# A split-token up projection in the last feed-forward part, with GpSimd making some low halves

**Trace summary.** The page is one execution under the profiler, slowest core; times in us unless marked ns, Lnnn a source line. Parts: engine busy times, 40 slices in busy tenths (PEclk is TensorE's granted clock), DMA queues, the critical chain, the costliest instruction groups (busy, mean ns, idle before and its releaser), DMA issues.

```text
span 481.9 us, 9007 instructions; the slowest of 8 cores (478.9 to 481.9 us)
## 1 busy us (share of the span) xinstructions
PE 463.4 (96%) x3638; PEld 439.6 (91%) x3638; DVE 228.3 (47%) x676; ACT 164.0 (34%) x368; POOL 38.2 (8%) x79
## 2 busy tenths in 40 slices
PE   1999999999999999999999999999999999999997
PEld 1999997776798999999999999999999999999996
DVE  2279877777422422332233412445251565656553
ACT  4349443654242311111111331311232434434341
POOL 4000000000103930000000200000041000000000
PEclk9999999999999999999999999999999999999999
DMA  7899520412099999999999999999898699940001
GB/s 222 253 333 333 201 110 22 147 56 88 0 292 324 340 340 341 346 343 341 318 339 339 351 346 342 345 326 354 271 297 279 235 311 322 339 173 1 1 2 44
DMA packets 18042, 117.71 MB, mean 244 GB/s; under 512 B 2128, under 2 KB 2384, under 8 KB 4688
## 3 DMA queue, kind: packets, MB, share of 16 engines
q1 hardware_dynamic: 17280, 115.49, 71.2%
q10 hardware_dynamic: 720, 1.64, 1.1%
HBM read 116.59 MB, written 0.52 MB: 243 GB/s over the span
## 4 chain that ended last, share of the span: by engine, by line
PE 89%; DVE 4%; ACT 3%; DMA 2%; issue 1%; SPq 0%; DVEq 0%
PE ps L498 48%; PE ps L503 17%; PE ps L751 8%; PE ps L840 6%; PE ps L715 3%; DMA ring<-wstream 2%; DVE acc L1188 1%; PE ps L588 1%; PE ps L700 1%; PE ps L611 1%; PE ps L805 1%; PE ps L622 1%; DVE wl L1149 0%; DVE hn L1333 0%; ACT wh L903 0%
## 5 line engine op out<-in xcount | busy, mean ns | idle before, releaser
L498 PE MATMUL ps<-hn,ring 128*128 128x130 f32 (+2 forms) x1920 | 226.1, 275 | 1.5 <-issue 0.9
L498 PEld LDWEIGHTS ps<-hn,ring 128*128 128x128 f32 x1920 | 221.7, 191 | 4.0 <-issue 1.2
L1084 ACT ACTIVATE tC<-tG,par 128x132 f32<-128x132 f32 (+1 forms) x44 | 21.8, 497 | 120.5 <-DVE tG L1347 120.4
L1346 DVE TENSOR_TENSOR tG<-ps,rstdN 128x130 f32<-128x130 f32 (+1 forms) x44 | 12.9, 293 | 77.2 <-PE ps L498 77.1
L751 PE MATMUL ps<-hid,ring 128*128 128x130 f32 x352 | 42.8, 275 | 0.9 <-DVE hid L1377 0.9
L751 PEld LDWEIGHTS ps<-hid,ring 128*128 128x128 f32 x352 | 41.0, 191 | 1.1 <-issue 1.1
L1188 DVE SCALAR_TENSOR_TENSOR acc<-a,par,acc 128x132 f32<-128x132 f32 x120 | 33.7, 350 | 0.3 <-ACT acc L928 0.3
L498 PE MATMUL ps<-hf,ring 128*128 128x162 f32 (+1 forms) x128 | 20.3, 323 | 10.8 <-DMA ring<-wstream 10.8
L467 POOL TENSOR_TENSOR ssum<-ssum,sq 128x130 f32<-128x130 f32 (+1 forms) x21 | 13.3, 635 | 209.8 <-ACT sq L1067 209.0
L498 PEld LDWEIGHTS ps<-hf,ring 128*128 128x128 f32 x128 | 19.8, 214 | 10.8 <-DMA ring<-wstream 10.8
L840 PE MATMUL ps<-u,ring 128*128 128x130 f32 x256 | 28.8, 275 | 0.0
(11 more groups left out here) (197 smaller groups left out, 566.0 us busy)
## 6 DMA issues: line engine op xcount, KB each, us to landing
ring<-wstream SPq DMA_DIRECT2D x102, 1024.0 KB, 17.4
xr<-xo SPq DMA_DIRECT2D x4, 608.0 KB, 13.8
bm<-bias ACTq DMA_DIRECT2D x5, 320.0 KB, 3.1
ringk<-wstream SPq DMA_DIRECT2D x1, 1024.0 KB, 19.1
ringv<-wstream SPq DMA_DIRECT2D x1, 1024.0 KB, 21.7
bm<-bias SPq DMA_DIRECT2D x3, 320.0 KB, 19.1
xgg<-xg SPq DMA_DIRECT2D x1, 652.0 KB, 5.3
wspr<-wsp SPq DMA_DIRECT2D x1, 512.0 KB, 3.5
```

Of the source, the lines that this page charges most:

```text
L498: mm = pe.matmul(out, weights(n, half, k), src[:, k, c0:c1], start=k == 0, stop=k == KB - 1)
L1084: act.activation(tC[:, b % 2, 0:n + 2], tG[:, b % 2, 2:n + 4], ACT.Identity, scale=col(dw + 2), bias=col(dw + 3)).then_inc(g_tap2, 1)
```

**Starting point.**

| what | before |
| --- | --- |
| time, median of 3 | 483.45 us |
| the profiled execution: time, span of its slowest core | 483.66 us, 481.9 us |
| PE busy | 463.4 us (96%) |
| PEld busy | 439.6 us (91%) |
| DVE busy | 228.3 us (47%) |
| ACT busy | 164.0 us (34%) |
| POOL busy | 38.2 us (8%) |
| granted TensorE clock, all slices | 0.9 or more |
| ACT, high half of a 128x1024 tile (L1121), mean | 1.04 us |
| DVE, scaling of an up block (L1489), mean | 0.29 us |
| ACT, result half out of PSUM, 512 columns (L1142) | 0.60 us |
| DMA packets | 18042, 117.71 MB |

**Reference program.**

```python
def conv_ffn(h, w_gate, w_up, dw_w, dw_b, w_down):
    g = causal_dwconv(h @ w_gate, dw_w, dw_b)          # 3 taps along the positions
    return (jax.nn.silu(g) * (h @ w_up)) @ w_down
# x = x + conv_ffn(rms_norm(x, g), ...); D_MODEL 1024, D_FF 2816, all float32
```

**Modification.** In the last feed-forward part the up projection is worked like the down projection: the normed tokens are split once (`uh`, `ul`) and stand, the up weights are split and move in three passes. An up group covers 4 blocks (512 columns; the last one 2 blocks, 256 columns) in 4 (2) tiles, one tile a block from block 1 on and all of group 0 behind gate 0. Its result has tokens on the partitions: ScalarE takes it out with the root as a scale by token (`rtok`), and TensorE turns it back, 128 columns at a time, into a bank that the multiplication reads. The scaling of up by VectorE goes. Up and down tiles alternate in the four split slots; the down projection lags by 4 blocks where it lagged by 2. The low halves of the down tiles of odd blocks are made by GpSimd, all others by VectorE. The weight pairs are laid out anew (two gates, two up tiles or two down tiles); their number stays 33.

```diff
 
-LAG = 2
-
-LAST = []
-for b in range(FB + LAG):
-    if b < FB:
-        LAST.append(("g", b))
-    if b >= LAG and (b - LAG) % 2 == 0:
-        LAST.append(("d", (b - LAG) // 2))
+
+GROUPS, LAG = (FB + 3) // 4, 4
+UPS = range(1, FB - 3)
+
+def group_size(j):
+    return min(4, FB - 4 * j)
+
+def up_tile(b):
+    return 1 + (b - 1) // 4, (b - 1) % 4
+
+LAST, USED = [("g", 0), ("u", 0, 0), ("u", 0, 1)], [("u", 0, t) for t in range(4)]
+for b in range(1, FB + LAG):
+    if b in UPS:
+        j, t = up_tile(b)
+        if t % 2 == 0:
+            LAST.append(("u", j, t // 2))
+        USED.append(("u", j, t))
+    if b < FB and b % 2 == 0:
+        LAST.append(("g", b // 2))
+    if b >= LAG:
+        if (b - LAG) % 2 == 0:
+            LAST.append(("d", (b - LAG) // 2))
+        USED.append(("d", b - LAG))
 LAST_PAIR = {what: P_FFN1 + i for i, what in enumerate(LAST)}
 NPAIRS = P_FFN1 + len(LAST)
+USE = {what: i for i, what in enumerate(USED)}
+SPLIT_PAIR = [(LAST_PAIR[(*what[:-1], what[-1] // 2)], what[-1] % 2) for what in USED]
 
 LAST_SLOTS = 4
-
-def split_at(b):
-    i = b - LAG - 1 + LAST_SLOTS
-    return i if LAST_SLOTS <= i < FB else None
+HIGH_AT = {0: (4, 5), 1: (6, 7), 2: (8, 9), 3: (10,)}
+HIGH_AT.update({b: (2 * b + 3, 2 * b + 4) for b in range(4, FB - 3)})
+HIGH_AT.update({b: (b + FB,) for b in range(FB - 3, FB)})
+LOW_AT = {0: (4, 5), 1: (6,), 2: (7, 8), 3: (9, 10), 4: (11,)}
+LOW_AT.update({b: (2 * b + 2, 2 * b + 3) for b in range(5, FB - 2)})
+LOW_AT.update({b: (b + FB,) for b in range(FB - 2, FB)})
+assert sorted(sum(HIGH_AT.values(), ())) == sorted(sum(LOW_AT.values(), ())) == list(range(LAST_SLOTS, len(USED)))
+
+POOL_LOW = [USE["d", b] for b in range(1, FB, 2)]
+LOW_AT = {b: tuple(i for i in at_ if i not in POOL_LOW) for b, at_ in LOW_AT.items()}
+
+def low_count(i):
+    return sum(1 for n in range(i + 1) if (n in POOL_LOW) == (i in POOL_LOW))
+
+TURN_AT_BLOCK = {1: 0, 4: 1, 8: 2, 12: 3, 16: 4, 19: 5}
 
...
         tC = at("tC", r_f + 8 * (MIX + 4), [P, 2, MIX])
         tU = at("tU", r_f + 16 * (MIX + 4), [P, 2, OUT])
         hid = at("hid", r_f + 24 * (MIX + 4), [P, 2, OUT])
+        hidl = at("hidl", r_f + 16 * (MIX + 4), [P, 4, P], F32R)
+        assert 4 * 4 * P <= 16 * (MIX + 4)
         r_g = r_f + 32 * (MIX + 4)
         vm = at("vm", r_g, [P, GB, OUT])
         u = at("u", r_g + 4 * GB * OUT, [P, GB, OUT])
...
         r_split1 = (r_g, r_g + 8 * GB * OUT, r_g + 12 * GB * OUT, r_k)
         wh1 = [at(f"wh1_{i}", o, [P, 1024], F32R) for i, o in enumerate(r_split1)]
         wl1 = [at(f"wl1_{i}", o + 4096, [P, 1024], F32R) for i, o in enumerate(r_split1)]
-        hidl = at("hidl", r_g + 4 * GB * OUT + 4096, [P, 4, P], F32R)
+        uh = at("uh", r_g + 4 * GB * OUT, [P, KB, P], F32R)
+        ul = at("ul", r_g + 4 * GB * OUT + 4096, [P, KB, P], F32R)
         result = at("result", r_g + 4 * GB * OUT, [P, D])
+        ut = at("ut", r_k + 8192, [P, 2, HALF])
 
         PAIR = 8192
...
                     before = max(i for i in range(n) if SLOT[i] == SLOT[n])
                     what = LAST[before - P_FFN1] if before >= P_FFN1 else None
                     if what and what[0] == "g":
-                        sp.wait_ge(f_used, 2 * what[1] + 2)
+                        sp.wait_ge(f_gate, 2 * what[1] + 2)
                     elif what:
-                        sp.wait_ge(f_lo, 2 * what[1] + 2)
+                        for half in range(2):
+                            sp.wait_ge(*low_sem(USE[(*what[:-1], 2 * what[-1] + half)]))
                     elif T_K // 2 <= before < T_OUT // 2:
                         sp.wait_ge(w_lo, 2 * (before - T_K // 2) + 2)
                     else:
...
             for n in (2, 3):
                 for m in range(KB):
                     norm_sum(n, m)
+
+            for i in POOL_LOW:
+                pair, half = SPLIT_PAIR[i]
+                pool.wait_ge(f_hi, i + 1)
+                pool.tensor_tensor(wl1[i % LAST_SLOTS][:], ring[SLOT[pair]][:, half * 1024:(half + 1) * 1024],
+                                   wh1[i % LAST_SLOTS][:].bitcast(F32), ALU.subtract).then_inc(f_lop, 1)
 
         @block.tensor
         def _(pe):
...
                     mm.then_inc(w_used, 1)
 
             def last_gate(b):
-                pair = LAST_PAIR["g", b]
+                pair = LAST_PAIR["g", b // 2]
                 landed(pair)
                 if b >= 2:
                     pe.wait_ge(g_ext, FB + b - 1)
                 else:
                     pe.wait_ge(x_add, 2 * KB + 3)
-                plain(pair, 0, bank(b % 2, 0, OUT), hn, 2, MIX,
-                      (lambda k: pe.wait_ge(hn_done, 2 * KB + k + 1)) if b == 0 else None).then_inc(f_used, 1)
-                if b >= 2:
-                    pe.wait_ge(up_out, FB + b - 1)
-                plain(pair, 1, bank(2 + b % 2, 0, P), hn, 4, MIX).then_inc(f_used, 1)
+                plain(pair, b % 2, bank(b % 2, 0, OUT), hn, 2, MIX,
+                      (lambda k: pe.wait_ge(hn_done, 2 * KB + k + 1)) if b == 0 else None).then_inc(f_gate, 1)
 
             def residual():
                 for m in range(KB):
                     pe.matmul(bank(5 + m // 4, m % 4 * P, (m % 4 + 1) * P), x[:, m, 4:MIX], ident[:], start=m % 4 == 0, stop=False)
 
+            def token_roots():
+                pe.wait_ge(st_exp, 5)
+                pe.matmul(bank(7, 0, 1), rstdN[:, 4:MIX], ident[:, 0:1], start=True, stop=True).then_inc(rt_done, 1)
+
             def split_ready(i):
-                pe.wait_ge(f_lo, i + 1)
+                pe.wait_ge(*low_sem(i))
                 return wh1[i % LAST_SLOTS], wl1[i % LAST_SLOTS]
+
+            def last_up(j, t):
+                if t == 0:
+                    if j == 0:
+                        pe.wait_ge(ul_done, 1)
+                    elif j >= 2:
+                        pe.wait_ge(ut_done, j - 1)
+                n = P * group_size(j)
+                per = 1024 // n
+                w = split_ready(USE["u", j, t])
+                for kk in range(per):
+                    k, ks = per * t + kk, slice(kk * n, (kk + 1) * n)
+                    mm = passes(bank(up_bank(j), 0, n), (uh[:, k, :], ul[:, k, :]), (w[0][:, ks], w[1][:, ks]), k == 0, k == KB - 1)
+                mm.then_inc(f_used, 1)
+
+            def last_turn(j):
+                pe.wait_ge(ut_done, j + 1)
+                if j == 1:
+                    pe.wait_ge(rt_in, 1)
+                elif j >= 2:
+                    pe.wait_ge(f_hid, 4 * (j - 1))
+                for i in range(group_size(j)):
+                    mm = pe.transpose(bank(turned_bank(j), i * P, (i + 1) * P), ut[:, j % 2, i * P:(i + 1) * P], ident[:])
+                mm.then_inc(ut_turn, 1)
 
             def last_down(b, half, w):
                 ks = slice(half * HALF, (half + 1) * HALF)
                 return passes(bank(5 + half), (hidh[:, b % 4, :], hidl[:, b % 4, :]), (w[0][:, ks], w[1][:, ks]), False, b == FB - 1)
 
+            def down_whole(b):
+                w = split_ready(USE["d", b])
+                pe.wait_ge(f_hidl, b + 1)
+                for half in range(2):
+                    mm = last_down(b, half, w)
+                mm.then_inc(f_used, 1)
+
             for b in range(FB):
+                if b in UPS:
+                    last_up(*up_tile(b))
+                if b == 1:
+                    last_turn(0)
                 last_gate(b)
                 if b == 0:
                     norm_stats(3)
                     residual()
+                    for t in range(4):
+                        last_up(0, t)
+                    token_roots()
                 if b >= LAG:
-                    w = split_ready(b - LAG)
-                    pe.wait_ge(f_hidl, b - LAG + 1)
-                    for half in range(2):
-                        mm = last_down(b - LAG, half, w)
-                    mm.then_inc(f_dused, 1)
-
+                    down_whole(b - LAG)
+                if b > 1 and b in TURN_AT_BLOCK:
+                    last_turn(TURN_AT_BLOCK[b])
+
+            down_whole(FB - LAG)
             for half in range(2):
-                for b in range(FB - LAG, FB):
-                    w = split_ready(b)
+                for b in range(FB - LAG + 1, FB):
+                    w = split_ready(USE["d", b])
                     pe.wait_ge(f_hidl, b + 1)
                     mm = last_down(b, half, w)
                     if half:
-                        mm.then_inc(f_dused, 1)
+                        mm.then_inc(f_used, 1)
                     elif b == FB - 1:
                         mm.then_inc(f_down, 1)
 
...
                 act.activation(u[:, b, :], u[:, b, :], ACT.Gelu_apprx_tanh).then_inc(u_gelu, 1)
             act.preload_act_table_set(ROOTS)
             def last_split(i):
-                pair = LAST_PAIR["d", i // 2]
+                pair, half = SPLIT_PAIR[i]
                 act.wait_ge(w_in[SLOT[pair]], LANDED[pair])
                 if i >= LAST_SLOTS:
```

(93 more changed lines are left out.)

**Forecast.** TensorE, never idle in the last feed-forward part, bounds the kernel: 38.4 - 27.7 - 2.9 - 3.1 - 0.4 = 4.3 us less, with 0.3 us for stalls, predicting 479.4 us, range 477.9 to 482.2.

**Outcome.** Change in run time: +2.2%.

| | before | after |
| --- | --- | --- |
| time, median | 483.56 us | 493.88 us |
| span of the slowest core, profiled execution | 481.9 us | 491.7 us |
| ratio to before, 95% interval | | 1.0215 (1.0203 to 1.0228) |

What follows compares the result with a forecast made beforehand.

Steps and rivals of the forecast that it cites:

- at most 3.6 us of 9.5: Last feed-forward part, GpSimd: one 1024-column low half per two blocks (9.5 us), at 0.46 us for 128 columns.
- VectorE's load: Last feed-forward part: VectorE 3.6 us, ScalarE 3.5 us a block of about 4.75, with 1 to 2 us to spare.
- Its own terms: Per block: VectorE 3.00 us, less 0.29 scaling, plus half of 1.22; ScalarE 2.05, plus half of 1.04 and a quarter of 0.6.
- TensorE's sum: Last feed-forward part: 38.4 us of plain up products go; 27.7, 2.9, 3.1 and 0.4 us come; 4.3 us less.
- the term for stalls: 0.3 us, for the start, where TensorE has the residual to do while the tokens are split.
- Two of its terms: 22 transposes on TensorE at 0.14 us each, 3.1 us; 176 plain up products removed at 0.218 us each, 38.4 us.
- one average block for all 22: Last feed-forward part: the other engines must keep up with a TensorE block of about 4.75 us.
- every pass at 0.23: TensorE, last feed-forward part: further split products taken at 0.23 us each; 120 of 512 columns make 27.7 us at 0.231.
- The way to the other side: Alternating order ties ScalarE and VectorE to TensorE, or GpSimd is slow: block 5.0 to 5.1 us, 485 us; slower 0.09.

**Why the prediction was wrong.**

**The main cause, which it missed.** In the last feed-forward part an operand in float32 is split into a high half (ScalarE copies it) and a low half (what VectorE's or GpSimd's subtraction leaves), and a product is worked in three passes of TensorE. The forecast gave GpSimd one low half of 1024 columns for two blocks and checked only that GpSimd itself would be in time: at most 3.6 us of 9.5. That it would slow VectorE stood at nothing in the sum, and this step failed. GpSimd stayed within that bound (2.34 to 2.41 us for eight of its eleven tiles, 3.1 for three). But while its subtraction of two SBUF inputs runs, VectorE's subtraction that makes the hidden block's low half, with both inputs in SBUF too, doesn't get through: it took 1.8 to 2.33 us and not 0.29, in eleven of 22 blocks, ending some 0.15 us after GpSimd's, and 20.7 us of VectorE's time went in this way, more than the 13.4 us (11 x 1.22) it was spared. With only 8 of GpSimd's 1024 columns subtracted (the run with the sliver) the kernel took 480.83 us, not 493.88: 13 us, more than the whole loss. With GpSimd filling its tiles for the same 2.3 us in place of subtracting, which reads nothing, it took 484.82 us: 9 of the 13 us are the shut-out. The other 4 are the lateness of the last tile with its low clock: up to the last gate projection the runs with the fills and with the sliver are alike (97.8 us from the first), and from there to the last pass they take 14.2 and 10.2 us. By the Trainium skill, "SBUF — State Buffer", section "Who interferes with whom", "A DVE instruction with two SBUF inputs contends with a GpSimd instruction that reads SBUF", and not with one that only writes. The traces agree on both halves: 2.3 us under the subtraction, 0.29 us under the fills; and 0.28 us for the product that has one input in PSUM.

**VectorE's load.** Forecast: 3.6 us of a block of about 4.75, with 1 to 2 us to spare. Its own terms add up to less: 3.00 - 0.29 + 0.61 = 3.3 us for VectorE, and 2.05 + 1.04 + 0.15 = 3.2 for ScalarE where it says 3.5. The run with the sliver has 3.3 and 3.2 (13.04 and 12.76 us in four blocks). Measured in the changed kernel: 16.67 us in four blocks of 19.86, 4.2 us a block, and TensorE loses 1.1 us in four blocks against the run with the sliver (18.72). GpSimd's share is what used up the slack: with all low halves on VectorE it was busy for 14.95 us in four blocks, and TensorE didn't wait. In the kernel before, whose VectorE has 2 us a block to spare, the same use of GpSimd was worth nothing either way (483.65 us).

**TensorE's sum was somewhat too small, and so was the term for stalls.** Forecast: 4.3 us less work, for split up products, turns and roots, and 0.3 us of stalls. In the run with the sliver, whose clock stayed up, TensorE was busy for 458.0 us where 463.4 were taken before, 5.4 us less. Two of its terms were mis-sized: a turn's four transposes took 0.4 us, not 4 x 0.14, and to take 8 of a block's 16 plain products away spared 1.79 us (3.49 to 1.70), not 1.74. Against it stand waits of 0.74 and 1.44 us, 2.2 us and not 0.3. The two errors partly cancel: that run was 0.5% faster than before (480.83 us), 1.4 us short of the forecast 479.4, and it leaves GpSimd's share of the work out.

**The end was not worked out at all.** The forecast took one average block for all 22. In the last blocks no up tile is left, since up runs ahead and down lags by four, so TensorE has about 3.2 us a block; the chain through VectorE and ScalarE (scaling of the gate, taps, SiLU, hidden block, both halves, and one tile's high and low half between) takes 4.4 to 5.6 us even with nothing on GpSimd. With all low halves on VectorE TensorE waited 1.2 and 3.5 us there, and the kernel took 486.99 us, still slower than before; so the split up projection by itself lost in this arrangement. Giving the hidden block precedence over the tile in the last three blocks changed nothing (487.48 us). In the run with the sliver, whose VectorE makes every second of these tiles only, the blocks came 3.6 to 4.4 us apart on VectorE, and TensorE waited 1.44 us. With GpSimd shutting VectorE out they came 5.1 to 5.6 us apart (457.49, 462.62, 467.69, 473.26). No run tried a smaller lag or an up projection that ends later, so it stays open whether the split up projection wins with another end.

**The clock, a loss of its own.** After the waits of 2.7 and 3.9 us at the end the granted clock was 0.50, the level of 1.2 GHz, for most of the last fifteen passes (0.50 from 477.9 to 479.5 us and from 483.4 to 487.4): they started every 0.42 us and not every 0.23. The last twelve took 4.8 us (483.42 to 488.26) in place of 2.8, the three before them 0.6 us more than at the full clock. The forecast had counted every pass at 0.23.

**The way to the other side** was named (the engines tied together, GpSimd slow beside VectorE) and priced at 485 us for a loss in the middle alone, with a block of 5.0 to 5.1 us. The middle was about as it said, a block of 4.97 us (four at 19.86). From the first gate to the last the changed kernel took 102.3 us, before 103.5, and with the sliver 97.8: 4.5 us lost. The end lost more and made it 493.88: 18.2 us from the last gate to the last pass, against 10.2 in the run with the sliver.

**What to carry to other kernels.**

Before work moves from VectorE to GpSimd, list which of VectorE's instructions then overlap it with both inputs in SBUF: each can be held until GpSimd's instruction ends, here up to 2.3 us a time to spare it 1.22. Here such a relief was free only in the kernel before, whose VectorE had 2 us a block to spare, and there it brought nothing (483.65 us). When a change makes one operand run ahead and another lag, work out the last blocks apart from the average one: there the fast engine has less to do for each step of the slow chain, and a wait of a few microseconds can cost the clock as well.

**What the runs showed of the hardware.**

- A held VectorE instruction appears as a long one (0.29 us becomes 2.33), and the idle time noted before it stays as it was (0.38 us, for the high half), so the list of waits doesn't name the hold: the mean by form (1.23 us in place of 0.29) and the timeline give it away.
- It works both ways: GpSimd's subtraction took 3.09 to 3.14 us when VectorE's subtraction of 1.22 us, with both inputs in SBUF, had started first, and 2.34 to 2.41 otherwise.
- Cores differ in whether the clock falls: in one execution with the same wait of 3.2 us, twelve passes took 2.9 us on one core and 5.3 on another, and the two cores' spans were 478.4 and 483.0 us.
